# Hybrid trunk on one core: the sample rows of the output projection go to the first sweep in fp32, their scores come in three parts, and the seam and the end are ordered otherwise

### What is the reference?

```
# even layer
o = einsum('ble,ed->bld', concat([ya, yb]), w_out)      # e = 2048, d = 1024
x1 = x + rmsnorm(o, g_post)
# odd layer, on h = rmsnorm(x1, g_pre), 8 heads of 128
q, k, v, z, f_logit = split(h @ w_in)
f_cum = cumsum(concat([past_logf, log_sigmoid(f_logit)]))
s = q @ k_all.T * scale + f_cum[query] - f_cum[key]     # causal; sample rows: 256 cached keys + 32 own
y = x1 + rmsnorm((silu(z) * softmax(s) @ v_all) @ w_out_odd, g_post)
```

### What does the change do?

The 32 sample rows leave the third sweep. In the first sweep each unit has a step more, `out_sample`: four fp32 matmuls with the 32 sample columns of y as the stationary operand and a quarter (256 columns) of the raw weight block as the moving one, each into 32 partitions of its own of one bank. It stands ahead of the unit's row tiles, in unit 0 behind them. The load of block u waits until `out_sample` of block u-2 has run (`smp_mm`), up to block 17. The sums are copied to SBUF behind the first sweep. The third sweep has two row tiles.

In attention (all heads but the last) the sample rows' 288 scores are three matmuls of 96 keys, into partitions 0, 32 and 64 of one bank, and the mask is added by a small bf16 matmul; VectorE reads three parts. At the seam the turn of tile 7 stands between blocks 5 and 6 of a value chunk and no longer behind it, the last gate chunk goes to bank 7 and no longer to bank 2, and the gate sums and their turn come one step later. At the end the last tile's mean comes ahead of its second gain, and its last step and its store are made in halves.

```diff
@@ load_rows (sync)
             if idx >= W_OE + 2 and idx < W_F:
                 sp.wait_ge(S("oe_lo"), idx - 1 - W_OE)
+            if idx >= W_OE + 2 and idx < W_OE + 18:
+                sp.wait_ge(S("smp_mm"), idx - 1 - W_OE)
...
@@ the last store
-            sp.wait_ge(S("y_done"), n + 1)
-            sp.dma_start(dst, X1T[n % 2][0:rows, :]).then_inc(S(f"y_stored{n % 2}"), 16)
+            parts = 2 if n == len(FINAL) - 1 else 1
+            for c in range(parts):
+                cols = slice(c * (D // parts), (c + 1) * (D // parts))
+                sp.wait_ge(S("y_done"), n + 1 + c)
+                sp.dma_start(dst[:, cols], X1T[n % 2][0:rows, cols]).then_inc(S(f"y_stored{n % 2}"), 16)
...
@@ tensor
+    PART = D // 4
+    def sample_part(q):
+        return PB[4][q * DEC:(q + 1) * DEC, 0:PART]
+    PART3 = (PAST + DEC) // 3
+    def sample_scores(k):
+        return PB[3][k * DEC:(k + 1) * DEC, 0:PART3]
...
                 mm(out, ysh[:, own], wh[:, cols], start=first, stop=False)
-                if t != SMP:
-                    mm(out, ysl[:, own], wh[:, cols], start=False, stop=False)
+                mm(out, ysl[:, own], wh[:, cols], start=False, stop=False)
...
+        def out_sample(u):
+            k = u % 16
+            pe.wait_ge(S(f"w_raw{u % 2}"), loads_of_slot(tile_no(W_OE + u, 1, 0)))
+            y = YB[:, k, SEQ:TOK] if k < 8 else YA[:, k - 8, SEQ:TOK]
+            raw = WRAW[:, (W_OE + u) % 2, :, :].rearrange("p k c -> p (k c)")
+            for q in range(4):
+                last = mm(sample_part(q), y, raw[:, q * PART:(q + 1) * PART], start=k == 0, stop=k == 15)
+            last.then_inc(S("smp_mm"), 1)
...
         for sweep in range(3):
-            tiles = range(3 * sweep, 3 * sweep + 3)
+            tiles = range(3 * sweep, min(3 * sweep + 3, NB))
...
                 units_ready(u)
+                if 0 < u < 16:
+                    out_sample(u)
                 for j, t in enumerate(tiles):
...
+                if u == 0:
+                    out_sample(u)
...
-        for j, t in ((2, SMP), (0, 6), (1, 7)):
+        for j, t in ((0, 6), (1, 7)):
...
-        project_chunk(w_v, u_v, 1, HH, HL)
+        project_chunk(w_v, u_v, 1, HH, HL, ks=range(0, 6))
         pe.wait_ge(S("o_g"), 18)
         turn_h1(7)
+        project_chunk(w_v, u_v, 1, HH, HL, start=False, ks=range(6, KT))
         pe.wait_ge(S("h1_lo"), 17)
-        project_chunk(w_f, u_f, 2, HH, HL)
+        project_chunk(w_f, u_f, 2, HH, HL, bank=7)
...
@@ scores
+            if b == NB and not masked:
+                for k in range(3):
+                    cols = slice(SEQ + k * PART3, SEQ + (k + 1) * PART3)
+                    mm(sample_scores(k), q, KALL[:, cols], stop=k < 2)
+                mm(sample_scores(2)[:, PART3 - DEC:PART3], IDENTB[0:rows, 0:rows], MASKD[0:rows, 0:rows],
+                   start=False).then_inc(S("sc_mm"), 1)
+                return
...
-                if not attend and i == 3:
+                if not attend and i == 4:
                     sum_forget()
-                if not attend and i == 4:
+                if not attend and i == 5:
                     turn_sums()
...
@@ vector, the end
-        for h in range(6, 18):
+        for h in range(6, 17):
             out_gained(h)
...
+        out_mean(8)
+        out_gained(17)
+        out_rows(8, parts=2)
```

More of the change, by code:

```diff
@@ L253, in hybrid_trunk @@
     YSL3 = at("YSLD", ys_at + 3 * P * 4, [P, 3 * P], f32r)
+    SMPS = at("SMPS", ys_at + 6 * P * 4, [P, D // 4])
     r = Region(A_R5, A_W)
@@ L621, in _ @@
         for name, n in (("ssd_stored", 16), ("conv_stored", 6), ("gv_stored", 1), ("lf_stored", 2),
-                        ("k_stored", 16), ("v_stored", 16), ("y_stored0", 5), ("y_stored1", 4)):
+                        ("k_stored", 16), ("v_stored", 16), ("y_stored0", 6), ("y_stored1", 4)):
             sp.wait_ge(S(name), 16 * n)
@@ L776, in key_wait, with project_chunk @@
                 pe.wait_ge(S("masks"), 1)
-        def project_chunk(w, u, c, hi, lo, start=True, stop=True, ready=None, ks=range(KT)):
+        def project_chunk(w, u, c, hi, lo, start=True, stop=True, ready=None, ks=range(KT), bank=None, read=0):
+            bank = c if bank is None else bank
             if c == 0:
@@ L782, in project_chunk @@
             if start and not (isinstance(u[2], int) and u[0] + u[1] * u[2] == 0):
-                pe.wait_ge(S(f"c_read{c}"), times(u, 1, 0))
+                pe.wait_ge(S(f"c_read{c}"), times(u, 1, read))
             cols = slice(c * CH, (c + 1) * CH)
@@ L790, in project_chunk @@
                 wh, wl = WH[:, slot(w), k, :], WL[:, slot(w), k, :]
-                mm(PB[c][:, 0:CH], wh, hi[:, k, cols], start=start and k == 0, stop=False)
-                mm(PB[c][:, 0:CH], wh, lo[:, k, cols], start=False, stop=False)
-                last = mm(PB[c][:, 0:CH], wl, hi[:, k, cols], start=False, stop=stop and k == KT - 1)
+                mm(PB[bank][:, 0:CH], wh, hi[:, k, cols], start=start and k == 0, stop=False)
+                mm(PB[bank][:, 0:CH], wh, lo[:, k, cols], start=False, stop=False)
+                last = mm(PB[bank][:, 0:CH], wl, hi[:, k, cols], start=False, stop=stop and k == KT - 1)
             if ks[-1] == KT - 1:
@@ L1091, in _ @@
                             pe.wait_ge(S("s_read"), 24)
+                        if t == 3:
+                            pe.wait_ge(S("smp_out"), 1)
                         if t >= 4:
@@ L1096, in _ @@
                             pe.wait_ge(S("h1_lo"), 6)
-                    out_step(t, u, j).then_inc(S("p_chunk"), 1)
+                    out_step(t, u, j).then_inc(S("p_chunk"), 2 if t == NB - 1 else 1)
+                if u == 0:
+                    out_sample(u)
         units_ready(46)
         units_ready(47)
-        for j, t in ((2, SMP), (0, 6), (1, 7)):
+        for j, t in ((0, 6), (1, 7)):
             out_step(t, 46, j)
-            out_step(t, 47, j).then_inc(S("p_chunk"), 2)
+            out_step(t, 47, j).then_inc(S("p_chunk"), 3)
         w_f = tile_no(W_F, 1, 0)
@@ L1269, in turn_steps @@
                     j = i // 3
-                    project_chunk(tile_no(W_QKVZ + j, 4, p), tile_no(W_QKVZ - OE_UNITS + j, 4, p), i % 3, HH, HL)
+                    project_chunk(tile_no(W_QKVZ + j, 4, p), tile_no(W_QKVZ - OE_UNITS + j, 4, p), i % 3, HH, HL,
+                                  read=-1 if not attend and i == 2 else 0)
                 if not project and i == 0:
@@ L1635, in token_high @@
                 return copy(high, src[:, 3 * sweep * P:3 * (sweep + 1) * P])
-            return copy(high[:, 0:2 * P + DEC], src[:, 6 * P:TOK])
+            return copy(high[:, 0:2 * P], src[:, 6 * P:SEQ])
         def prepare(u):
@@ L1656, in squares @@
             for c in range(2):
-                act.wait_ge(S("p_chunk"), 3 * (W_OE + 16 * (t // 3) + 15) + t % 3 + 1 if t < 6 else 3 * (W_OE + 46) + 2 * (place(t) - 5))
-                bank = PB[PAIRS[t % 4][c]]
                 if t == SMP:
-                    copy(OGT[2][0:DEC, c * HALF:(c + 1) * HALF], bank[DEC:2 * DEC, :]).then_inc(S("o_sq"), 1)
-                else:
+                    act.wait_ge(S("p_chunk"), 3 * (W_OE + 46))
+                    copy(OGT[2][0:DEC, c * PART:(c + 1) * PART], SMPS[c * DEC:(c + 1) * DEC, :]).then_inc(S("o_sq"), 1)
+                else:
+                    act.wait_ge(S("p_chunk"), 3 * (W_OE + 16 * (t // 3) + 15) + t % 3 + 1 if t < 6
+                                else 3 * (W_OE + 46) + 3 * (t - 5))
+                    bank = PB[PAIRS[t % 4][c]]
                     wait(act, "o_sq", 2 * place(t) + c)
@@ L1711, in _ @@
                 split_rows(W_F, WHS[1]).then_inc(S("w_high"), 1)
+            if u == 15:
+                act.wait_ge(S("smp_mm"), 16)
+                copy(SMPS[:, :], PB[4][:, 0:PART]).then_inc(S("smp_out"), 1)
             if sweep < 2 and k == 15:
@@ L1741, in read_f @@
             act.wait_ge(S("p_chunk"), 3 * W_F + (1, 2, 5)[c])
-            copy(FRAW[:, c * CH:(c + 1) * CH], PB[c][0:HEADS_C, 0:CH]).then_inc(S(f"c_read{c}"), 1)
+            copy(FRAW[:, c * CH:(c + 1) * CH], PB[(0, 1, 7)[c]][0:HEADS_C, 0:CH]).then_inc(S(f"c_read{c}"), 1)
         squares(SMP)
@@ L2259, in lows @@
             else:
-                tt(YSL[u % 3][:, 0:2 * P], src[:, 6 * P:SEQ], high[:, 0:2 * P].bitcast(f32), ALU.subtract)
-                last = tt(high[:, 2 * P + DEC:2 * P + 2 * DEC], src[:, SEQ:TOK], high[:, 2 * P:2 * P + DEC].bitcast(f32),
-                          ALU.subtract)
+                last = tt(YSL[u % 3][:, 0:2 * P], src[:, 6 * P:SEQ], high[:, 0:2 * P].bitcast(f32), ALU.subtract)
             if u >= 2:
@@ L2279, in gained @@
                 bank = PB[PAIRS[t % 4][c]]
-                dve.wait_ge(S("o_sq"), 2 * place(t) + c + 1)
+                dve.wait_ge(S("o_sq"), 2 * place(t) + (2 if t == SMP else c + 1))
                 if t == SMP:
-                    tt(og[0:DEC, cols], bank[0:DEC, :], og[0:DEC, cols], ALU.add).then_inc(S("o_g"), 1)
```

(38 more changed lines are left out.)

### What does the profiler show before the change?

How to read it: one execution, slowest core, us unless ns; L and a number is a source line. 1 busy time by engine, 2 the same in 40 slices (tenths; PEclk the granted TensorE clock), 3 DMA queues, 4 the chain that set the end, 5 groups by cost and what they waited for, 6 DMA issues and landing times.

```text
span 1557.1 us, 26394 instructions
## 1 busy us (share of the span) xinstructions
PE 1526.9 (98%) x9409; PEld 1413.2 (91%) x9409; DVE 830.2 (53%) x1921; ACT 675.4 (43%) x1258; POOL 444.6 (29%) x268
## 2 busy tenths in 40 slices
PE   7999999999999999999999899999999999999998
PEld 6999999999999999988888898999999999988786
DVE  5547777776884231446475244545454554545532
ACT  6434443443233322345465344544454545455321
POOL 1214544452121111244343231322222222314200
PEclk9999999999999999999999999999999999999999
DMA  5122122213102111254456446624241424213122
GB/s 156 43 71 75 61 86 79 73 33 98 42 27 58 41 40 40 69 185 152 162 187 144 62 76 46 76 47 70 36 75 42 68 43 72 47 59 143 55 99 72
DMA packets 129513, 121.11 MB, mean 78 GB/s; under 512 B 10291, under 2 KB 113293, under 8 KB 129453
## 3 DMA queue, kind: packets, MB, share of 16 engines
q1 hardware_dynamic: 129452, 120.32, 31.7%
HBM read 101.64 MB, written 18.66 MB: 77 GB/s over the span
## 4 chain that ended last, share of the span: by engine, by line
PE 90%; ACT 4%; DVE 3%; issue 2%; DMA 0%; POOL 0%; SPq 0%; ACTq 0%; DVEq 0%; POOLq 0%
PE PB L767 85%; PE PB L771 5%; ACT L1358 1%; ACT L1826 1%; DVE SB L1955 0%; ACT SB L1920 0%; ACT WH L1352 0%; DVE XT L1958 0%; DVE M L1958 0%; ACT SQJ L1392 0%; DMA XS<-in_x_prompt_dram 0%; DMA WOR<-in_w_out_odd_dram 0%; DVE XS L1955 0%; DVE ST L1958 0%; POOL WL L633 0%
## 5 line engine op out<-in xcount | busy, mean ns | idle before, releaser
L767 PE MATMUL PB<-HH,WH 128*128 128x352 f32 x1872 | 626.5, 335 | 2.6 <-DVE HL L1951 1.6
L767 PE MATMUL PB<-HH,WL 128*128 128x352 f32 x1872 | 602.3, 322 | 0.0
L767 PE MATMUL PB<-HL,WH 128*128 128x352 f32 x1872 | 601.4, 321 | 0.0
L767 PEld LDWEIGHTS PB<-HH,WH 128*128 128x128 f32 x1872 | 351.9, 188 | 17.2 <-issue 9.2
L767 PEld LDWEIGHTS PB<-HL,WH 128*128 128x128 f32 x1872 | 352.9, 189 | 5.8 <-issue 3.3
L767 PEld LDWEIGHTS PB<-HH,WL 128*128 128x128 f32 x1872 | 352.1, 188 | 0.0
L633 POOL TENSOR_TENSOR WL<-WRAW,WH 128x1024 fp32r<-128x1024 f32 x81 | 199.3, 2460 | 525.6 <-ACT WH L1352 518.8
L1352 ACT ACTIVATE WH<-WRAW 128x1024 fp32r<-128x1024 f32 x112 | 118.0, 1053 | 14.4 <-DMA WRAW<-in_w_out_even_dram 6.3
L1920 ACT ACTIVATE SB<-SB,small 128x128 f32<-128x128 f32 (+8 forms) x72 | 53.9, 748 | 105.9 <-DVE small L1955 105.9
L767 PE MATMUL PB<-PT,VTOK 128*128 128x128 f32 (+2 forms) x624 | 81.5, 274 | 0.0
L767 PEld LDWEIGHTS PB<-PT,VTOK 128*128 128x128 f32 (+1 forms) x624 | 78.3, 191 | 1.5
(11 more groups left out here) (316 smaller groups left out, 2424.7 us busy)
## 6 DMA issues: line engine op xcount, KB each, us to landing
WRAW<-in_w_out_even_dram SPq DMA_DIRECT2D x48, 512.0 KB, 3.5
WRAW<-in_w_in_even_dram SPq DMA_DIRECT2D x44, 512.0 KB, 3.8
WRAW<-in_w_in_odd_dram SPq DMA_DIRECT2D x32, 512.0 KB, 8.2
ACSB<-acs_rows SPq DMA_DIRECT2D x16, 528.0 KB, 5.3
NFB<-nf_rows SPq DMA_DIRECT2D x8, 656.0 KB, 3.8
XS<-in_x_prompt_dram SPq DMA_DIRECT2D x8, 512.0 KB, 6.3
XT<-in_x_prompt_dram SPq DMA_DIRECT2D x8, 512.0 KB, 5.2
x_rows<-OG SPq DMA_DIRECT2D x8, 512.0 KB, 5.8
```

Source lines behind the costliest of these rows:

```text
L767: return pe.matmul(out, lhsT, rhs, start=start, stop=stop)
```

### What were the times without the change?

| what | before |
| --- | --- |
| time, median of 3 runs | 1559.44 us |
| the profiled execution: its time, its span | 1558.85 us, 1557.1 us |
| TensorE matmul busy | 1526.9 us (98%) |
| VectorE, ScalarE, GpSimd busy | 830.2 us (53%), 675.4 us (43%), 444.6 us (29%) |
| chain that ended last | TensorE 90%, ScalarE 4%, VectorE 3%, issue 2% |
| granted TensorE clock | 0.998 of full speed |
| first sweep: start of unit 0, start of unit 2 | 649.85 us, 658.14 us |
| high part of a 128x1024 weight block (ScalarE) | 1.05 us |
| scores of the sample rows, 288 keys, mean of one record (two per matmul) | 418 ns, x16 |
| wait of TensorE for the FRAW read at the seam (ScalarE) | 0.6 us |
| turn to HH and HL at unit 13: waits of TensorE for XT, three in all | 2.0 us |
| chain at the end behind the last matmul | squares 0.70, gain 0.70, mean 0.09, root 0.21 and 0.21, last rows 1.28 us |
| issue of the last store, end of the span | 1553.99 us, 1557.1 us |

### What was expected?

TensorE, 98% busy, was taken to bound every stage touched. Sweeps 0.4 us, seam 2.6, scores 1.4 and end 1 made 5.4 us of gain, so 1554.0 us was predicted, range 1549.5 to 1558.0 us.

### Faster or slower?

Run time went up by 0.82%.

The changed kernel took 1572.87 us (median of 4 runs, 1571.47 to 1574.74), beside 1559.78 us for the kernel before: ratio 1.0082, 95% interval 1.0065 to 1.0100. It is 13 us slower. The forecast was 1554.0 us.

The account below looks back on a forecast made before the run.

Parts of the forecast that it names:

- The held slot, one wait of 2 us: First sweep: block 2 loads only behind unit 0, ready near 661 us, 2 us after TensorE wants it; later blocks fit.
- The third sweep gains 14.5 us less 2.5 us of waits: Third sweep: sixteen units lose 14.5 us of sample-tile matmuls; longer waits at units 7 and 13 take back 2.5 us.
- The step's cost, 0.6 us: First sweep's sample step: 0.43 us for 256 columns plus switching, 0.6 us a unit, 9.6 us in all.
- The 0.17 us for switching: Sample step in the first sweep: switching was put at 0.17 us in each unit.
- Narrow matmuls run side by side: Sample step: two column groups run side by side in the SSD stage; if four do, 256 columns cost about 0.43 us.
- The rival, four groups one after another: Sample step: 1.7 us a unit, 27 us in all, kernel at 1571 us; any slower result was given 0.08.
- Seam, scores and end, 5.0 us together: Outside the sweeps: seam waits 2.6 us less, scores in parts 1.4 us over seven heads, end 1 us.

### Why was the prediction wrong?

The main cause of the slower time is the move of the sample rows into the first sweep, and more than half of it is the raw weight slot that is now held until TensorE has read it: by the traces of the two kernels the move lost 18.8 us, 10.7 us of them by the hold and 8.1 us because its matmuls cost more than the third sweep gave back. The prediction expected the move to gain 0.4 us. Three of its terms failed:

| term of the move, us | predicted | measured |
| --- | --- | --- |
| holding the raw slot: waits and what follows them | 2.0 lost | 10.7 lost |
| four narrow matmuls in each of 16 units | 9.6 lost | 12.8 lost |
| third sweep, 14.5 us of matmuls less, with new waits | 12.0 gained | 4.7 gained |

The 10.7 us are what the 23.5 us lost up to the turn at unit 13 of the second sweep leave when the 12.8 us are taken off: 5.6 us of waits for loads, 3.1 us of half clock, 1.2 us of waits at the start of the second sweep, which the kernel without the hold doesn't have, and 0.8 us without a name. Whole kernels agree with this. With the rest of the change alone the kernel took 1553.6 us, with all of it 1572.9 us; with the move made on another copy of the weights (the high part), so that no load waits, it took 1562.1 us. Of the 19.3 us that the move cost, 10.8 us are the hold and the waits on it, by medians of different sets of runs. The remaining 8.6 us are what the sample step costs TensorE in the first sweep (12.8 us) less the little that the third sweep gave back.

Point by point:

- **The held slot, one wait of 2 us: the step that failed first.** That the hold delays the block of unit 2 was right, and with the semaphore mended the one wait at unit 2 was 2.0 us. But the step asks the other slot's semaphore: odd units wait for the block after their own, which itself can't be loaded until the step before has run. That gave waits of 3.79 us at unit 1 and 1.81 us at unit 5; the load that unit 5 waited for was issued at 675.63 us behind four other transfers of 512 KB (671.1 to 673.2 us) and landed some 5.9 us later, where the median is 3.5 us. Mending the semaphore alone gave 4.7 us (1568.2 us). It could be read in the code: the count came from block 45 + u, the semaphore's name from u. The size was wrong too: even with the right semaphore the kernel with the hold is 6.1 us slower than the one without it, for a wait of 2.0 us, as a half-clock stretch (1.6 us) and 1.1 us of waits at the start of the second sweep come on top; 1.4 us of it aren't named.
- **Nothing was counted for the clock.** Each idle stretch of TensorE in the first sweep was followed by matmuls 0.43 us apart in place of 0.23 us, which is the lower clock level (1.2 GHz); two such stretches cost 3.1 us there, and one more came in the third sweep. The Trainium skill, page "TensorE: Matmul & The Clock Gate", Part 1, states that the clock is gated by how busy the engine has been; the trace agrees, with 1.2 GHz behind each of the two waits.
- **The third sweep gains 14.5 us less 2.5 us of waits: mis-sized, and a step that failed by itself.** The waits were 7.7 us and a half clock came on top; by the stretches of the trace the sweep gave 4.7 us. Leaving 12.7 us of the sample tile's matmuls out of the kernel before made it only 2.6 us faster (1558.75 us). With the loads of that sweep cut to one row as well the waits fell from 7.5 to 4.0 us and the kernel took 1551.5 us. So about half of the waits come from the loads of the weight blocks, and the rest stays with hardly any load: work in line on ScalarE and VectorE, of the norm or of splitting the weights, which no run told apart. The prediction priced only the shorter units at the turns and left out the loads.
- **The step's cost, 0.6 us: too small.** It was 0.80 us, 12.8 us in place of 9.6 us. The 0.17 us for switching match what is left of the 1.02 us in the SSD stage when four pairs of narrow matmuls at 0.21 us are taken off; there it is paid once for sixteen records, here each unit pays it for a single group of four. As the step took 0.80 us and the four matmuls that it replaced 0.91 us, the move could have gained 1.7 us at best.
- **Narrow matmuls run side by side: right.** The prediction read from the SSD stage that two column groups share the time of one, and took four to do so too. With one matmul in place of four the unit took 4.86 us and not 4.88 us. The rival, four groups one after another (27 us and 1571 us in all), came close to the measured time by luck and is false: its mechanism isn't there, the time came from elsewhere. The Trainium skill, page "TensorEngine Tiling (Array Packing)", Key Properties, states that tiles work independently and that changing the tiling mode drains the engine; the first half the traces bear out, and the gaps around the step fit the second.
- **Seam, scores and end, 5.0 us together: right within the noise, with one wait wrong.** Alone they made the kernel 0.45% faster (1553.6 us beside 1561.4 us; 5.9 us by the profiled spans). The scores gave 1.3 us in seven heads (1.4 predicted) and the end 1.0 us (1.0), so the seam gave 3.5 us and not 2.6 us. TensorE's wait for the running sums of the gates (INC, 1.6 us) went and that for the low part of the last tile (HL) fell by 1.0 us. The wait for the copy of the gate logits (FRAW, 0.6 us) went only with this part alone; in the whole changed kernel it stands ahead of the second value chunk with 0.64 us.

The forecast of 1554 us lies by the time of the kernel without the move (1553.6 us), since it took the move to be worth almost nothing; nearly the whole error is the move.

### What carries over to other kernels?

Before matmuls are moved out of a stage, ask what its next limit is: here the turns taken away were 12.7 us and the kernel got 2.6 us shorter, and cutting the stage's loads freed 7.3 us more. A new reader of a double-buffered slot moves the buffer's release to its own place in time, so count the lead that the load has left, and check that the semaphore waited on is that slot's. A step in a narrow array shape has a fixed cost each time it interrupts full-width matmuls; fill all column groups, since three further ones cost 0.02 us, and gather such steps into few places (which no run here tried).

### What did the runs show of the hardware?

- Four fp32 matmuls of 32 stationary columns into four partition groups took the time of one: 4.88 us a unit with four, 4.86 us with one.
- Putting a single narrow fp32 matmul of 256 columns between full-width fp32r ones cost 0.78 us; how much of the fixed part is the change of shape and how much the change of type wasn't separated.
- Idle stretches of 3.8, 1.8 and 2.0 us of TensorE in the first sweep were each followed by a half-clock stretch, which cost 1.6 us every time. The length of the idle stretch alone didn't decide it: in the third sweep 1.85 us idle at 831 us of the changed kernel was followed by full clock, and 1.93 us idle at the same turn of the kernel without the hold by 3.4 us at the lower level.
